# Shorter routing chain, the third expert's weights in the prompt's buffers, and matmuls of constants in TensorE's gaps

## The chip, the cores and the metric

One NeuronCore of a Trainium2 chip runs the whole program. The metric is device time in microseconds (us), the median over runs. Five engines run their own instruction streams, coupled by semaphores: TensorE (PE; its weight loads are shown apart as PEld), VectorE (DVE), ScalarE (ACT), GpSimd (POOL) and SyncE (SP). SP issues nearly all DMAs.

## The reference, cut to what matters

One layer of a hybrid decoder, all fp32: 512 prompt tokens, and 8 sequences of 8 new tokens with 4096 cached positions each. Attention and a pooling group come first, then the mixture of experts:

```python
g_prob = softmax(xf @ w_group + b_group); g_w, g_idx = top_k(g_prob, 1)          # 1 of 4 groups
e_in = (xf @ w_expert + b_expert).reshape(-1, 4, 8)[arange, g_idx[:, 0]]
e_top, e_loc = top_k(e_in, 2); weights = softmax(e_top) * g_w                     # 2 of its 8 experts
experts = g_idx * 8 + e_loc
y = sum over the two of weight * (silu(x @ w_gate[e]) * (x @ w_up[e])) @ w_down[e]
```

A token is 1024 wide, an expert 512, and there are 32 experts. Each of w_gate, w_up and w_down is 2048 KB per expert.

## The kernel before, in words

Data are kept transposed: 1024 features as 8 tiles (`KT`) of 128 partitions, tokens along the free axis. `hP` holds the prompt's normed input (8 tiles of 512 tokens), `hS` the 64 sample tokens; `qP`, `kP`, `vP` are the prompt's q, k and v and later scratch. `ring` is six slots of 2 MB, `wbuf` a seventh. `B[0..7]` are the PSUM banks.

**Attention.** The sample sequences are taken in four pairs (`pe_pair`). A pair scores 8 chunks of cached keys, then sums 8 chunks of values. Between chunks each engine calls a point `g`, 0 to 127 over the four pairs (96 to 111 are the last pair's key chunks, 112 to 127 its value chunks, two points to a chunk). Work of the prompt is put at these points by tables written by hand: `mix_at` (output projection, one of 8 tiles of four matmuls, L1549), `square2_at` and `sum2_at` (squares and their sums for the second norm), then at 121 to 125 the norm's sums, root, spread and scaling (DVE L1045), after which GpSimd adds the shift to all 8 tiles (L470). The key and value chunks pass through six buffers, and SP asks for a next one when TensorE has used one up (`kv_used`).

**Routing.** After the last pair TensorE projects the sample tokens (L1575, `mixS`), multiplies the prompt's tokens by the router's weights (`route_part`, L1581), turns the projected sample tokens back (L1586), forms the scores (L1595, L1603), and transposes all tokens into rows (`turn_tok`, L1613), which ScalarE copies and stores to `h2d` in HBM. DVE chooses group and experts for all five tiles of 128 tokens (`TT` = 5; the fifth is the sample's 64) by a chain of small operations (L1080 to L1116), in which each waits for the one ahead (`then`). It raises `hot`; TensorE ranks tokens within experts (L1619 to L1621); DVE works out rows and blocks (L1120 to L1154), raises `listed`, and counts overflow blocks (L1158 to L1167, `count_ready`). TensorE sums the lists of token rows (`list_sum`, L1637); DVE makes the table `tblS` of them (L1173 to L1177). GpSimd reads the block count, clears `Xg`, and gathers the first block's rows from `h2d` (L484).

**Experts.** There is a block of up to 64 tokens for each expert (32 blocks in this run). `pe_expert(i, p)` does block 2i + p: gate and up products (L1665, 64 matmuls), transposes of the next block's rows (L1651) and of the activations (L1675), down product (L1686, 16). `eslot[p]` holds gate, up and down weights of one expert for each parity p. `load_expert` (SP, L372) asks for a weight two blocks ahead as soon as TensorE has done with its slot (`gate_done`, `gate_up`, `down`). GpSimd scatters each result to `y2` in HBM (L520), which SP filled with zeros before (L385); the last block's result is joined from SBUF. At the end `y2` is read back, weighted, combined and stored.

**SP's order** behind the last value chunk: w_ada 10, gate 0, up 0, down 0, then behind `mixS` w_ada 11, down 1 and the fill of `y2`, then gate 1 and up 1 as the two last `ada_part` products on TensorE free their slots (L388, L390), then `load_expert(2, 0, 0)` and on.

## Time and profile before

| | us |
|---|---|
| median of 3 runs (1056.7 to 1057.4) | 1056.77 |
| the profiled execution | 1056.82 |
| its span | 1055.0 |
| TensorE busy, of the span | 873.8 (83%) |
| DVE, ACT, POOL busy | 251.9, 256.2, 118.3 |
| bytes moved by DMA | 406.60 MB, mean 385 GB/s |

Times in the profile count from the span's start. A DMA is shown by its issue and by the time from issue to landing. Matmul records come in pairs: an fp32 matmul is two of them. What follows "<-" is what an engine waited for. "POOL" rows are rough. A trace can lack a few per cent of the matmul records.

### The profile page before, as it was taken

The page shows a single profiled execution, that of the slowest core. Times are in us where ns is not written, and L with a number is a line of the kernel's source. Part 1 is how long each engine was busy: PE and PEld are TensorE (multiplying, and loading weights), DVE is VectorE, ACT ScalarE, POOL GpSimd, SP SyncE. Part 2 cuts the span into 40 slices and gives each one's busy share as a digit, 9 for nine tenths or more (in the row PEclk, how much of TensorE's full clock was granted, in tenths as well). Part 3 has the DMA queues.
Part 4 walks back from the last instruction along what each step waited for, and adds up shares of the span by engine and source line. Part 5 has one row for each costly group of instructions (what it writes and reads, how often), then busy time and mean ns, then how long its engine had stood idle before and what let it go on. Part 6 is the DMA issues. An engine that isn't in the chain of part 4 may idle for free. (4 is left out here: it accounts for less than half of the span.)

```text
span 1055.0 us, 18729 instructions
## 1 busy us (share of the span) xinstructions
PE 873.8 (83%) x7006; PEld 449.9 (43%) x7006; DVE 251.9 (24%) x668; ACT 256.2 (24%) x671; POOL 118.3 (11%) x184
## 2 busy tenths in 40 slices
PE   4999989989959889999759987777777777777784
PEld 2433455335413563355544444444434434334343
DVE  0431210446025455233710000000000000000008
ACT  3312333146223563242301110110110110111111
POOL 0000220000000000004122111111111111111110
PEclk9999989999969999999769999999999999999996
DMA  9988999999899899979989999999999999999975
GB/s 369 420 297 318 394 404 387 399 387 385 287 397 385 315 394 387 364 259 409 417 325 423 427 425 425 426 429 426 426 428 425 425 429 425 426 427 427 426 290 182
DMA packets 109712, 406.60 MB, mean 385 GB/s; under 512 B 16491, under 2 KB 21228, under 8 KB 94802
## 3 DMA queue, kind: packets, MB, share of 16 engines
q1 hardware_dynamic: 102514, 393.65, 94.0%
q0 software_dynamic: 5344, 9.26, 2.3%
q10 hardware_dynamic: 1792, 2.88, 0.7%
q8 instruction: 36, 0.59, 0.2%
q14 instruction: 26, 0.21, 0.1%
HBM read 393.60 MB, written 20.20 MB: 392 GB/s over the span
## 5 line engine op out<-in xcount | busy, mean ns | idle before, releaser
L1665 PE MATMUL bank<-ring,big 128*64 128x256 f32 x2048 | 235.3, 384 | 72.7 <-DMA ring<-in_w_up 42.3
L1665 PEld LDWEIGHTS bank<-ring,big 128*64 128x64 f32 x2048 | 148.9, 138 | 171.4 <-DMA ring<-in_w_up 54.1
L1686 PE MATMUL bank<-ring,big 128*64 128x512 f32 x512 | 116.9, 598 | 15.2 <-ACT big L837 15.2
L835 ACT ACTIVATE big<-bank 128x256 f32<-128x256 f32 x32 | 12.3, 385 | 387.1 <-PE bank L1665 387.1
L1198 DVE TENSOR_TENSOR big<-big,bank 128x256 f32<-128x256 f32 x32 | 13.5, 421 | 304.0 <-ACT big L835 304.0
L1485 PE MATMUL bank<-hP,ring 128*128 128x512 f32 x160 | 71.7, 601 | 0.0
L1373 PE MATMUL bank<-ring,part 128*32 128x512 f32 x432 | 60.1, 643 | 13.5 <-DMA ring<-in_kT 13.5
L1686 PEld LDWEIGHTS bank<-ring,big 128*64 128x64 f32 x512 | 34.5, 136 | 77.1 <-issue 54.3
L484 POOL DMA_INDIRECT big<-h2d,topi x35 | 36.9, 1055 | 262.7 <-PE bank L1651 260.2
L1380 PE MATMUL bank<-ring,big 128*32 128x128 f32 x1728 | 58.0, 283 | 4.6 <-DMA ring<-in_v 4.6
L1202 DVE COPY big<-bank 128x512 f32<-128x512 f32 x32 | 22.1, 691 | 150.9 <-PE bank L1686 150.9
L1380 PEld LDWEIGHTS bank<-ring,big 128*32 128x32 f32 x1728 | 46.6, 113 | 15.4 <-issue 12.8
L520 POOL DMA_INDIRECT y<-big,topi x31 | 31.9, 1028 | 138.7 <-DVE big L1202 138.7
L1485 PEld LDWEIGHTS bank<-hP,ring 128*128 128x128 f32 x160 | 29.8, 191 | 40.1 <-issue 39.9
L931 DVE CUSTOM_DVE_ANT_0 big<-bank,cst 128x256 f32<-128x256 f32 x64 | 24.5, 421 | 83.2 <-PE bank L1373 83.1
L661 ACT ACTIVATE big<-bank 128x256 f32<-128x256 f32 x64 | 23.9, 379 | 68.9 <-DVE bmax L931 68.8
L679 ACT ACTIVATE big<-big,ebias 128x256 f32<-128x256 f32 x64 | 31.7, 498 | 8.7 <-DVE ebias L954 8.6
L470 POOL TENSOR_SCALAR hP<-hP,modT 128x512 f32<-128x512 f32 x8 | 12.4, 1567 | 189.8 <-DVE hP L1045 189.8
L1541 PE MATMUL bank<-hP,ring 128*128 128x512 f32 x64 | 28.9, 597 | 1.7 <-DVE ring L1003 1.7
L672 ACT ACTIVATE big<-bank 128x512 f32<-128x512 f32 x32 | 18.8, 588 | 44.0 <-PE bank L1404 43.9
L1549 PE MATMUL bank<-hP,ring 128*128 128x512 f32 x64 | 29.3, 604 | 0.0
L1651 PE MATMUL bank<-cst,big 128*128 128x128 f32 x132 | 22.1, 291 | 8.4 <-DMA big<-h2d,topi 8.4
(324 smaller groups left out, 926.4 us busy)
## 6 DMA issues: line engine op xcount, KB each, us to landing
ring<-in_w_gate SPq DMA_DIRECT2D x32, 2048.0 KB, 27.3
ring<-in_w_up SPq DMA_DIRECT2D x32, 2048.0 KB, 27.5
ring<-in_w_down SPq DMA_DIRECT2D x32, 2048.0 KB, 27.3
ring<-in_kT SPq DMA_DIRECT2D x216, 256.0 KB, 8.3
ring<-in_v SPq DMA_DIRECT2D x216, 256.0 KB, 5.6
ring<-in_w_ada SPq DMA_DIRECT2D x12, 2048.0 KB, 13.8
wbuf<-in_kT SPq DMA_DIRECT2D x40, 256.0 KB, 8.3
wbuf<-in_v SPq DMA_DIRECT2D x40, 256.0 KB, 8.2
```

The source lines that it names most:

```text
L484: pool.indirect_dma_start(Xg[p], None, h2d, bass.IndirectOffsetOnAxis(gix[p][:, :], 0), bounds_check=2 * NT - 1, oob_is_err=False).then_in ...
L520: pool.indirect_dma_start(y2, bass.IndirectOffsetOnAxis(six[p][:, :], 0), Yo[p], None, bounds_check=4 * NT - 1, oob_is_err=False)\
L661: ins = act.activation(unused[2 * (c % 4) + n], B[c % 2][:, BLK * n:BLK * (n + 1)], ACT.Copy, accum_out=gsum[:, 2 * c + n:2 * c + n + 1])
L679: act.activation(L[:, BLK * n:BLK * (n + 1)], L[:, BLK * n:BLK * (n + 1)], ACT.Exp, bias=ebias[:, n:n + 1], accum_out=esum[:, n:n + 1]).th ...
L931: ins = dve.tensor_tensor_reduce(L[:, CH * c + BLK * n:CH * c + BLK * (n + 1)], B[c % 2][:, BLK * n:BLK * (n + 1)], C["jbias"], 1.0, FLOOR ...
L1373: last = pe.matmul(B[c % 2][32 * j:32 * j + 32, :], qst[:, i, j, :], k_at(x)[:, :, j, :], start=i == 0, stop=i == 1)
L1380: last = pe.matmul(B[4][32 * j:32 * j + 32, 128 * i:128 * i + 128], p[:, 32 * j:32 * j + 32], rhs[:, 128 * j:128 * j + 128], start=first, ...
L1485: last = pe.matmul(zbank[m][:, :], zw[:, k, 128 * m:128 * m + 128], hP[:, k, :], start=k == 0, stop=k == KT - 1)
L1541: last = pe.matmul(B[5 + m % 2][:, :], wo[0][:, k, 128 * m:128 * m + 128], mP[:, k, :], start=k == 0, stop=k == 3)
L1549: last = pe.matmul(B[5 + m % 2][:, :], wo[1][:, k, 128 * m:128 * m + 128], mP[:, 4 + k, :], start=k == 0, stop=k == 3)
L1665: last = pe.matmul(B[1 + w][64 * f:64 * f + 64, 0:256], xv[:, c, h, :], wv[:, k, 256 * f:256 * f + 256], start=k == 0, stop=k == KT - 1)
L1686: last = pe.matmul(B[4 + p][64 * h:64 * h + 64, :], av[:, c, f, :], wv[:, k, 512 * h:512 * h + 512], start=k == 0, stop=k == FF // 128 - 1)
```

## The change

1. SP no longer fills `y2`. GpSimd scatters zeros to the rows of the last block alone, whose results are not scattered, and SP waits for that at the end.
2. Gate and up weights of expert 2 are loaded into `hP` and into `qP` with `kP`, behind `h2_turn` 8 and `weights_summed`; the loads behind them are reordered (gate 4 and up 4 take expert 0's slots, down 4 waits for the third down product), and TensorE's first two pairs of blocks stand outside its loop. Scratch that lay in `hP` moves to `vP` and `kP`.
3. `mix_at`, `square2_at` and `sum2_at` are drawn together; the second norm stands three points earlier (`NORM2` = 118). ScalarE adds the shift to tiles 0 to 3, GpSimd to 4 to 7. The route products stand at points 126 and 127, and the prompt's scores are formed inside the last pair. Token transposes stand between the steps of the sample's chain.
4. DVE chooses in two parts, `choose(0, 4)` for the prompt ahead of the sample's chain and `choose(4, 5)` behind it. Six operations on ten columns become four.
5. `keep_busy(n)` multiplies constants into `B[4]`: four times ahead of the wait for `listed`, four ahead of that for `count_ready`, three behind the second list sum.

```diff
             sp.dma_start(eslot[1][2], wd[1]).then_inc(e_full[1][2], 16)
-            sp.wait_ge(s["zeroed"], 5)
-            sp.dma_start(y2.rearrange("(p j) n -> p j n", p=128), zeros.unsqueeze(1).to_broadcast([128, 4 * NT // 128, 512]))\
-                .then_inc(s["filled"], 16)
             sp.wait_ge(s["ada_part"], 11)
             sp.dma_start(eslot[1][0], wg[1]).then_inc(e_full[1][0], 16)
...
+            sp.wait_ge(s["h2_turn"], 8)
+            sp.dma_start(hP[:, :, :].rearrange("p k n -> p (k n)"), wg[2]).then_inc(extra_full[0], 16)
+            sp.wait_ge(s["weights_summed"], 1)
+            for h, half in enumerate((qP, kP)):
+                sp.dma_start(half[:, :, :].rearrange("p k n -> p (k n)"), wu[2][:, 2048 * h:2048 * h + 2048]).then_inc(extra_full[1], 16)
+            sp.wait_ge(s["gate_done"], 1)
+            sp.dma_start(eslot[0][0], wg[4]).then_inc(e_full[0][0], 16)
+            sp.wait_ge(s["gate_up"], 1)
+            sp.dma_start(eslot[0][1], wu[4]).then_inc(e_full[0][1], 16)
+            sp.wait_ge(s["down"], 1)
+            sp.dma_start(eslot[0][2], wd[2]).then_inc(e_full[0][2], 16)
+            load_expert(3, 1, 1)
+            sp.wait_ge(s["down"], 3)
+            sp.dma_start(eslot[0][2], wd[4]).then_inc(e_full[0][2], 16)
+            load_expert(5, 1, 3)
+            with sp.Fori(3, NE // 2 - 1) as i:
...
-            for k in range(KT):
+            for k in range(4, KT):
...
                 gather(n % 2)
+            pool.sem_inc(s["settle"], 1)
+            pool.tensor_copy(zix, tblS[:, 1, ds(2 * n_last + 1, 1)]).then_inc(s["placed"], 1)
+            pool.wait_ge(s["placed"], 6 + NT // 64)
+            pool.indirect_dma_start(y2, bass.IndirectOffsetOnAxis(zix, 0), zeros, None, bounds_check=4 * NT - 1, oob_is_err=False)\
+                .then_inc(s["zero_rows"], 16)
...
-            pool.wait_ge(s["filled"], 32)
...
-        mix_at = {107: (0,), 109: (1,), 110: (2,), 111: (3, 4), 113: (5,), 116: (6,), 119: (7,)}
-        square2_at = {108: 0, 110: 1, 111: 2, 112: 3, 113: 4, 114: 5, 117: 6, 120: 7}
-        sum2_at = {110: 0, 112: 1, 113: 2, 114: 3, 115: 4, 116: 5, 118: 6, 120: 7}
+        mix_at = {107: (0,), 108: (1,), 109: (2,), 111: (3, 4), 112: (5,), 114: (6,), 116: (7,)}
+        square2_at = {108: 0, 109: 1, 110: 2, 112: 3, 113: 4, 114: 5, 115: 6, 117: 7}
+        sum2_at = {109: 0, 110: 1, 112: 2, 113: 3, 114: 4, 115: 5, 116: 6, 117: 7}
+        NORM2 = 118
+        shift_at = {NORM2 + 5: (0, 1), NORM2 + 6: (2, 3)}
+        route_at = {126: (0, 1, 2, 3), 127: (4, 5, 6, 7)}
...
+                for k in shift_at.get(g, ()):
+                    act.wait_ge(s["h_scaled2"], k + 1)
+                    act.activation(hP[:, k, :], hP[:, k, :], ACT.Identity, bias=modT[:, 3 * KT + k, 0:1]).then_inc(s["h2_shifted"], 1)
+                if g == 127:
+                    act.wait_ge(s["route_parts"], 1)
+                    act.activation(zr[:, 0:NP], B[6][:, :], ACT.Copy).then_inc(s["route_copied"], 1)
...
+            def toks_out(a, b):
+                for t in range(a, b):
+                    tok_out(t)
+                    if t % 2:
+                        tok_store(t // 2)
+            toks_out(0, 2)
+            act.wait_ge(s["res1S"], 2)
+            act.wait_ge(s["stored"], 5 * 16)
+            act.activation(sqS, xS, ACT.Square).then_inc(s["sqS_done"], 1)
+            toks_out(2, 4)
+            act.wait_ge(s["sumS_out"], 1)
+            act.activation(rS, B[2][:, NS:2 * NS], ACT.Sqrt, scale=1.0 / D, bias=C["eps"]).then_inc(s["rootS"], 1)
+            toks_out(4, 6)
+            act.wait_ge(s["routeS"], 1)
+            act.activation(zr[:, NP:NT], B[7][:, 0:NS], ACT.Copy).then_inc(s["routeS_copied"], 1)
+            toks_out(6, 10)
...
+            def choose(t0, t1):
+
+                N, ts, xs = t1 - t0, slice(t0, t1), slice(2 * t0, 2 * t1)
+                then(dve.tensor_copy(lg8[:, ts, 0:4], lg[:, ts, 0:4]))
+                for t in range(t0, t1):
+                    ins = dve.max(gtop[:, t, :], lg8[:, t, :])
+                then(ins)
...
+                                              ALU.mult, ALU.add))
+                then(dve.tensor_tensor(hotv[:, xs, :], C["iota"][:, 0:NE].unsqueeze(1).to_broadcast([128, 2 * N, 32]),
+                                       ek[:, xs].unsqueeze(2).to_broadcast([128, 2 * N, 32]), ALU.is_equal))
+                then(dve.tensor_tensor(hotm[:, ts, :], h4[:, ts, 0, :], h4[:, ts, 1, :], ALU.add))
+                if t1 == TT:
+                    then(dve.tensor_tensor(hotm[:, ts, :], hotm[:, ts, :], C["valid"][:, ts].unsqueeze(2).to_broadcast([128, N, 32]), ALU.mult))
+                for t in range(t0, t1):
+                    then(dve.tensor_tensor(cnt[:, t + 1, :], cnt[:, t, :], hotm[:, t, :], ALU.add))
+            dve.wait_ge(s["route_scores"], 1)
+            then(dve.tensor_tensor(lg[:, 0:TT - 1, :], B[5][:, 0:(TT - 1) * 36].rearrange("p (t n) -> p t n", n=36),
+                                   brt[:, :].unsqueeze(1).to_broadcast([128, TT - 1, 36]), ALU.add))
+            choose(0, TT - 1)
             dve.wait_ge(s["mixS_turned"], 1)
...
             then(dve.tensor_tensor(ost, ost, bno, ALU.add))
-            then(dve.tensor_tensor(ost, ost, ek, ALU.subtract))
-            then(dve.tensor_tensor(ost, ost, far, ALU.mult))
-            then(dve.tensor_tensor(blk_, ost, ek, ALU.add))
-
-            blk2 = blk_.rearrange("p (t k) -> p t k", k=2)
-            then(dve.scalar_tensor_tensor(blk2, blk2, 1.0, C["valid"].unsqueeze(2).to_broadcast([128, TT, 2]), ALU.add, ALU.mult))
+            then(dve.scalar_tensor_tensor(ost, bno, 1.0, ost, ALU.is_ge, ALU.mult))
+            then(dve.scalar_tensor_tensor(blk_, ost, 1.0, ek, ALU.add, ALU.add))
+
+            last_ = blk_[:, 2 * TT - 2:2 * TT]
+            then(dve.tensor_tensor(last_, last_, C["valid"][:, TT - 1:TT].to_broadcast([128, 2]), ALU.mult))
...
+                if pr == 3:
+                    pe.wait_ge(s["route_copied"], 1)
+                    for t in range(4):
+                        last = pe.matmul(B[5][:, 36 * t:36 * t + 36], zr[:, 128 * t:128 * t + 128], halves, start=True, stop=True)
+                    last.then_inc(s["route_scores"], 1)
...
-                if g == 123:
+                if g in route_at:
+                    for k in route_at[g]:
+                        last = route_part(k)
+                    if k == KT - 1:
+                        last.then_inc(s["route_parts"], 1)
...
                 last.then_inc(s["h2_turn"], 1)
-            for t in range(10):
+            turn_tok(0)
+            pe.wait_ge(s["mixS_copied"], 1)
+            for c in range(4):
+                last = pe.transpose(B[3][:, 128 * c:128 * c + 128], zoS[:, 128 * c:128 * c + 128], C["ident"])
+            last.then_inc(s["mixS_turned"], 1)
+            for t in range(1, 4):
+                turn_tok(t)
+            pe.wait_ge(s["sumS_ready"], 1)
...
+                last = pe.matmul(B[7][64 * h:64 * h + 64, 0:NS], wrt[:, k, :], hS[:, k, :], start=k < 2, stop=k >= KT - 2)
+            last.then_inc(s["routeS"], 1)
+            turn_tok(6)
+            pe.wait_ge(s["routeS_copied"], 1)
...
+            def keep_busy(n):
+                for _ in range(n):
+                    pe.matmul(B[4][:, :], C["ident"], C["causal"], start=True, stop=True)
+
...
+            keep_busy(4)
             pe.wait_ge(s["listed"], 1)
             list_sum(B[5], 1).then_inc(s["lists_summed"], 1)
...
+            keep_busy(4)
             pe.wait_ge(s["count_ready"], 1)
             n_last = pe.value_load(nint[0:1, 3 + NOV:4 + NOV], min_val=NE // 2 - 1, max_val=MAXBLK // 2 - 1)
             pe.wait_ge(s["weights_listed"], 1)
             list_sum(B[3], 2).then_inc(s["weights_summed"], 1)
+            keep_busy(3)
...
+                    parts = [wv[:, k, :] for k in range(KT)]
+                    if p or i is first_pair:
+                        pe.wait_ge(e_full[p][w], 16 * i + 16)
+                    elif i is second_pair:
+                        pe.wait_ge(extra_full[w], 16 + 16 * w)
+                        parts = [(qP, kP)[k // 4][:, k % 4, :] if w else hP[:, k, :] for k in range(KT)]
+                    else:
+                        pe.wait_ge(e_full[p][w], 16 * i)
                     for k in range(KT):
...
                         last = pe.matmul(B[4 + p][64 * h:64 * h + 64, :], av[:, c, f, :], wv[:, k, 512 * h:512 * h + 512],
                                          start=k == 0, stop=k == FF // 128 - 1)
                 last.then_inc(s["down"], 1)
-            with pe.Fori(0, n_last) as i:
+            for i in (first_pair, second_pair):
+                for p in range(2):
+                    pe_expert(i, p)
+            with pe.Fori(2, n_last) as i:
```

## Rows read from the trace of the kernel before

**Rows 1.** The page: DMA share in tenths over 40 slices, and the chain's shares.

```profile
DMA  9988999999899899979989999999999999999975
...
DMA 35%; PE 11%; DVE 2%; ACT 1%; issue 0%; POOL 0%; POOLq 0%; DVEq 0%
```

**Rows 2.** Windows: length, busy by engine, TensorE's clock, DMA share, GB/s.

```profile
452.00:458.00 6.00, 6.00 (x82) 3.99 (x81) 1.81 (x3) 4.50 (x15) 0.00 (x0) 1.00 0.07 12
...
509.00:547.00 38.00, 22.82 (x189) 16.41 (x190) 18.77 (x85) 10.23 (x19) 6.26 (x11) 0.63 0.98 392
547.00:549.32 2.32, 2.32 (x22) 1.51 (x20) 0.00 (x0) 0.00 (x0) 0.00 (x0) 0.93 0.01 2
549.32:560.00 10.68, 9.85 (x74) 5.10 (x72) 1.11 (x2) 1.26 (x3) 1.45 (x3) 1.00 0.92 362
560.00:1014.00 454.00, 358.33 (x2580) 189.31 (x2578) 33.95 (x61) 56.96 (x105) 75.14 (x123) 1.00 1.01 425
```

**Rows 3.** The chain that ended last: start, us, what.

```profile
532.08 9.60 DMA big<-h2d,topi
...
991.01 26.11 DMA ring<-in_w_up
```

**Rows 4.** SP's timeline: issue, us, line, what is moved.

```profile
499.72 0.64 SPq L385 DMA_DIRECT2D y<-uxr  x1
...
549.32 0.34 SPq L372 DMA_DIRECT2D ring<-in_w_gate  x1
...
582.97 0.33 SPq L372 DMA_DIRECT2D ring<-in_w_down  x1
```

**Rows 5.** TensorE's timeline: start, us, line, shapes, records, idle before.

```profile
472.93 3.70 PE L1549 MATMUL bank<-hP,ring 128*128 128x512 f32 x8
...
493.37 0.33 PE L1421 MATMUL bank<-cst,big 128*128 128x128 f32 x1 [1.39 <-ACT big L693]
...
494.44 3.65 PE L1575 MATMUL bank<-ring,hS 128*64 128x512 f32 x16 [0.64 <-ACT hS L699]
...
499.47 2.80 PE L1581 MATMUL bank<-hP,uxr 128*64 128x512 f32 x12
...
503.47 1.03 PE L1595 MATMUL bank<-uxr 128*128 128x36 f32 x8
...
515.94 0.44 PE L1619 MATMUL bank<-vP,ones 128*128 128x160 f32 x2
...
525.28 2.38 PE L1637 MATMUL bank<-kP,vP 128*64 128x50 f32 x40 [3.94 <-DVE kP L1154]
...
543.67 8.92 PE L1665 MATMUL bank<-ring,big 128*64 128x256 f32 x64 [0.77 <-ACT big L831]
...
557.93 7.08 PE L1665 MATMUL bank<-ring,big 128*64 128x256 f32 x64
...
570.34 7.08 PE L1665 MATMUL bank<-ring,big 128*64 128x256 f32 x64
```

**Rows 6.** DVE's timeline, choice and lists.

```profile
507.86 0.31 DVE L1080 TENSOR_TENSOR qP<-bank,uxr 128x144 f32<-128x144 f32 x1 [1.02 <-PE bank L1603]
...
514.15 1.10 DVE L1116 TENSOR_TENSOR vP<-vP,qP 128x32 f32<-128x32 f32 x5
...
521.75 0.17 DVE L1141 TENSOR_SCALAR qP<-qP 128x10 f32<-128x10 f32 x1
...
527.88 0.17 DVE L1167 CAST nint<-qP 1x18 int32<-1x18 f32 x1
```

**Rows 7.** GpSimd's timeline: shifts of the prompt, clearing before the gather.

```profile
488.06 12.38 POOL L470 TENSOR_SCALAR hP<-hP,modT 128x512 f32<-128x512 f32 x8 [189.78 <-DVE hP L1045]
...
529.68 0.53 POOL L491 MEMSET big<- 128x512 f32 x1 [25.28 <-issue]
```

**Rows 8.** DMA issues of the whole run: engine, count, KB each, median us to landing.

```profile
y<-uxr SPq DMA_DIRECT2D x1, 4608.0 KB, 36.2
...
big<-h2d,topi POOLq DMA_INDIRECT x35, 8.2
```

More of the change, by code:

```diff
@@ L111, in build_kernel @@
         late_parts = [part[:, 256:512], mS[:, 0:4, :].rearrange("p k t -> p (k t)")]
[L112 removed]
+        last_parts = [kP[:, 3, 256 * h:256 * h + 256] for h in range(2)]
         wpool = hP[:, 4, :].rearrange("p (g n) -> p g n", g=4)
@@ L150, in build_kernel @@
         y_scat = [sem(f"y_scattered{i}") for i in range(2)]
+        extra_full = [sem(f"extra_full{i}") for i in range(2)]
         e_full = [[sem(f"e_full{p}{i}") for i in range(3)] for p in range(2)]
@@ L1034, in prompt_softmax @@
                     norm_coef(dve, then, g2, 4)
-                if g == 122:
+                    then(dve.tensor_tensor(halves, C["ident"][:, 0:36], C["ident"][:, 64:100], ALU.add))
+                if g == NORM2 + 1:
                     dve.wait_ge(s["rooted2"], 1)
@@ L1051, in _ @@
                 dve_pair(pr, both)
-            then(dve.tensor_tensor(halves, C["ident"][:, 0:36], C["ident"][:, 64:100], ALU.add))
+            dve.wait_ge(s["stored"], 5 * 16)
+            then(dve.memset(lg8, OFF))
+            then(dve.memset(lg, 0.0))
+            then(dve.memset(cnt, 0.0))
+            then(dve.memset(tblS[:, :, MAXBLK:MAXBLK + 3], 0))
+            ek2 = ek.rearrange("p (t k) -> p t k", k=2)
+            hotv = hot.rearrange("p (x e) -> p x e", e=32)
+            h4 = hot.rearrange("p (t k e) -> p t k e", t=TT, k=2)
@@ L1082, in _ @@
-            then(dve.tensor_tensor(lg[0:NS, TT - 1, :], B[4][0:NS, (TT - 1) * 36:TT * 36], brt[0:NS, :], ALU.add))
-            then(dve.tensor_copy(lg8[:, :, 0:4], lg[:, :, 0:4]))
-            for t in range(TT):
-                ins = dve.max(gtop[:, t, :], lg8[:, t, :])
-            then(ins)
-            for t in range(TT):
-                ins = dve.max_index(gidx[:, t, :], gtop[:, t, :], lg8[:, t, :])
-            then(ins)
-            then(dve.tensor_copy(gif, gidx[:, :, 0]))
+            dve.wait_ge(s["route_scoresS"], 1)
@@ L1095, in _ @@
-            g4 = gtmp.rearrange("p (t g e) -> p t g e", t=TT, g=4)
-            then(dve.tensor_tensor(g4, lg[:, :, 4:36].rearrange("p t (g e) -> p t g e", g=4),
-                                   goh.unsqueeze(3).to_broadcast([128, TT, 4, 8]), ALU.mult))
-            then(dve.tensor_reduce(ein, g4.rearrange("p t g e -> p t e g"), AX.X, ALU.add))
-            for t in range(TT):
-                ins = dve.max(etop[:, t, :], ein[:, t, :])
-            then(ins)
-            for t in range(TT):
-                ins = dve.max_index(eidx[:, t, :], etop[:, t, :], ein[:, t, :])
@@ L1112, in _ @@
-            h4 = hot.rearrange("p (t k e) -> p t k e", t=TT, k=2)
-            then(dve.tensor_tensor(hotm, h4[:, :, 0, :], h4[:, :, 1, :], ALU.add))
-            then(dve.tensor_tensor(hotm, hotm, C["valid"].unsqueeze(2).to_broadcast([128, TT, 32]), ALU.mult))
-            for t in range(TT):
-                then(dve.tensor_tensor(cnt[:, t + 1, :], cnt[:, t, :], hotm[:, t, :], ALU.add))
-            dve.sem_inc(s["hot"], 1)
+            dve.tensor_tensor(edif, etop[:, :, 1], etop[:, :, 0], ALU.subtract).then_inc(s["g_exp_in"], 1)
```

120 lines of the change are left out of this document (51 added, 69 removed).

## The prediction, made before the changed kernel ran

> **What bounds the kernel now.** I read the page first. DMA is near full in nearly every slice, and the chain that ended last is mostly DMA [rows 1]. The windows then give the rate. From 560 to 1014 us the queues are full and move 425 GB/s, while before them the queues stand nearly empty at 547 to 549.3 and, earlier, at 452 to 458 [rows 2]. The chain of waits shows where the end is made: the last expert's up weights are issued at 991.01 and land 26.11 us later, at 1017.12 [rows 3]. What follows (last products, combination, stores) takes 1055.0 - 1017.1 = 37.9 us and is not touched. So the time is: when the steady stream of expert loads starts, plus the loads in it, plus 37.9 us. TensorE, 83% busy on the page, is no bound in that stretch. One expert block costs it 570.34 - 557.93 = 12.41 us from start to start while its weights are at hand [rows 5], and three loads cost more, as follows.
>
> **Price of a load.** The first streamed load is issued at 549.32 [rows 4]; the window behind it, 10.68 us long, moves 362 GB/s against 425 [rows 2], so 1.6 us are lost to the restart and the stream counts from 550.9. From there to 1017.12 lie 89 loads (gate, up and down of experts 2 to 30, and gate and up of 31): 466.2 / 89 = 5.24 us each, gathers and scatters included. A block's three loads are 15.7 us against 12.4 us of TensorE.
>
> **The fill.** SP's write of zeros over y2, 4608 KB [rows 8], goes away: 4.72 MB / 425 GB/s = 11.1 us of queue. One scatter of 128 rows takes its place in POOL's queue, 0.26 MB or 0.6 us, in a stretch where POOL waits for TensorE anyway; SP's wait for it at the very end is met 400 us early.
>
> **The third expert's gate and up.** They go out behind the second expert's. The queue before ended at 547.0 (full from 509, share 0.98 [rows 2]). Without the fill and with two more loads (2.10 MB, 4.9 us each bare) it ends at 547.0 - 11.1 + 9.9 = 545.8. The reordering of the output projection adds to that: its fifth tile now stands ahead of the second V chunk, and a tile is 3.70 us [rows 5], so a V buffer is asked for that much later, in the stretch where the queue has just been empty (452 to 458 [rows 2]). It may lose between nothing and 3.7 us of queue; I take 1.7, as the buffer asked for before it covers part: 547.5. That is still ahead of the next request, so the loads are hidden under the routing chain. If that cover were gone they would cost 2 x 5.24 = 10.5 us.
>
> **What is late next.** After them SP asks for gate 4 (when block 0's gate product is done, 549.32 before [rows 4]), up 4, down 2, and the three of expert 3: six loads, 6 x 5.24 = 31.4 us. Then it waits for the third down product before it may load down 4, because the slot is block 2's. In the trace that product frees its slot at 582.97 [rows 4]. Six loads from 550.9 end at 582.3; so the queue runs dry and restarts at 582.97 + 1.6 = 584.6. Behind that wait 81 loads remain to the last up: 584.6 + 81 x 5.24 = 1009.0 (with 5.238 unrounded, 1008.9). Against 1017.1 this is 8.2 us earlier, if the first expert starts when it does now. Every microsecond X by which it starts earlier moves 549.32 and 582.97 alike: gain = 8.2 + X, until X reaches about 6 and the queue itself (547.5 + 31.4 = 578.9, against 584.6 - X) sets the pace.
>
> **X, the routing chain.** The order on each engine has to be followed.
> (a) *Norm and route products earlier.* The sums move three points up (121 to 118). TensorE is gapless there, so what is put ahead of the sample's output projection pushes it. The route products (16 records in all, of which 12 take 2.80 us: 3.8 us) and the score products (1.03 us) now come before it, plus 0.6 us for ScalarE's copy between them; 1.4 us of present idle before the last transposes is filled [rows 5]. The projection ends at 494.44 + 3.65 + 4.0 = 502.1 instead of 498.1. The route products should not wait themselves: GpSimd's shifts are 12.38 / 8 = 1.55 us each [rows 7], four of them remain, scaling reaches the fifth tile at about 487.0, so they end near 493.2, and TensorE asks for the last four at about 493.9. That margin is thin.
> (b) *Sample chain.* From the projection's end to the scores in DVE was 507.86 - 498.09 = 9.8 us [rows 5, 6]. Token transposes now fill its gaps on TensorE and their copies on ScalarE; each can hold the chain by a part of a copy or by nothing. I take 9.9: scores at 512.0.
> (c) *Choice.* From 507.86 to 515.25 the choice takes 7.4 us for all five tiles [rows 6]. Four tiles (5.8 us by the same operations) run while DVE would wait for the projection. The score products end 4.5 us before the projection (3.65 us of it, and 0.9 of transposes and copy), at 497.6, so the four tiles end at 503.4, just as the transposed projection arrives. The fifth costs 16 small operations at 0.2 to 0.28 us, start to start: 3.4 us. Done at 515.4. The rank products before started at 515.94, since TensorE still turned tokens [rows 5]; now it has turned nearly all. Earlier by 0.5 us.
> (d) *List operations.* Six operations of ten columns become four, 0.2 us apiece [rows 6]: 0.4 us. `count_ready` comes 0.9 us earlier, and GpSimd's value load, two memsets and first gather follow it [rows 7].
> (e) *First gather.* It took 9.60 us [rows 3] beside the fill; all 35 gathers have a median of 8.2 [rows 8]. Between 0 and 1.4 us, I take 0.7.
> (f) *Matmuls of constants.* One is two records of a 512 column tile, 3.70 / 4 = 0.92 us [rows 5]; four are 3.7 us and stand in a gap of 3.94 us before the list sums [rows 5], so they end about when the lists are ready and may add up to 0.3 us. The sums themselves run 2.38 us at the lower clock, 1.2 GHz, and would be about 1.2 us faster at 2.4 GHz, but DVE is then busy with the overflow count until 528.05 [rows 6] and takes the lists only after it. Worth nothing. The middle four end near 531 and leave the second list sum at about 533; up 2, which waits for it, is not reached by the queue before 541, so nothing. The last three end at about 536, and TensorE then stands 4 to 5 us for the gather; before, in such a gap of 8.4 us, the clock had gone (mean 0.63 over 509 to 547 [rows 2]). Bounds for the first block: nothing, or the whole 8.92 - 7.08 = 1.8 us [rows 5]. I take nothing, since the row of 3.94 us idle is followed by a product at the low clock.
> Sum: X = 0.5 + 0.4 + 0.7 = 1.6, bounds -1.5 (ScalarE or GpSimd holds a, b or c by a copy each) and +4 (b and c fully hidden, e and f at their best).
>
> By the Trainium skill's page TensorE: Matmul & The Clock Gate, section "What's actually happening", the low clock is the default and activity releases it; by that rule alone the constants would buy the 1.8 us (rival 5). The trace agrees that idle TensorE falls to the lower level, and it shows idle left in front of the first expert that the constants do not fill. By the Trainium skill's page DMA: Bandwidth & Descriptors, section "Anatomy of one DMA", a transfer has a fixed cost of about 2.0 us; put in place of my 1.6 us for the restart it would make the time 0.4 us more. This trace has 1.6.
>
> **Sum.** The profiled execution took 1056.82 us for a span of 1055.0, and the median of three is 1056.77, so they are one. 1056.8 - 8.2 - 1.6 = 1047.0.
>
> **Rivals.**
> 1. *The stream never runs dry.* The routing ends 4 to 6 us earlier, or the clock is held as well: hole and fill are both won, up to 8.2 + 6 = 14 us. For it: so much of the choice is moved off. Against: the same products push the sample chain by 4.0 us. 1041.5 to 1045, about 1043.5. Chance 0.17.
> 2. *Routing later than now.* Route products wait for GpSimd at point 127, or token copies on ScalarE stand before the sample's root: X of -1 to -4. 1049.5 to 1053, about 1051. Chance 0.20.
> 3. *Slower.* The products at points 126 and 127 stand on the V chunks' path: a long wait for the shifts there holds the last buffer release, down 0, w_ada 11 and the sample chain together. Each microsecond costs one; it decides from X = -8.2, the first expert's gate done after 557.5. Had the norm not come earlier, GpSimd would end at 500.4 and X be about -5, so it takes more than that. Priced at 12 us late: 1060.5. Chance 0.04.
> 4. *The change doesn't do what it says*: SP's order puts the two loads where the queue is full, and the fill's 11 us only widen the hole. Then 8.2 disappears and X alone is left, within 0.2% of before. That 549.3 comes after a hole [rows 2], and the queue's end at 547.5, speak against it. 1055.2. Chance 0.03.
> 5. *The clock stays up.* The last constants keep TensorE at 2.4 GHz over the gap to the first expert, whose 64 products then take 7.08 us and not 8.92: 1.8 us more, 1045.2. Against it, the idle of 4 to 5 us left there. Chance 0.06. (It is the mechanism of the Trainium skill's clock gate section named above.)
> The forecast has 0.50, with a range of its own of 1045 to 1049.5.
>
> **How the numbers follow.** The range takes in most of rivals 1 and 2, through the bounds of X: 8.2 + 4 gives 1044.6 and a little of rival 1 beyond, 8.2 - 1.5 gives 1050.1: 1042.5 to 1051. About 0.2% (2.1 us) is what a measurement of this kernel can tell from no change. Faster by more than that: forecast, rivals 1, 2 and 5: 0.93. Within it: 0.03. Slower: 0.04.
>
> **What would show each step.** The changed profile should have no y<-uxr write; gate 4 issued at 547 to 549; a queue nearly without a hole there but a dip of one or two microseconds at about 581, in front of down 4; the sample's projection ending at about 502; ranks at about 515.4; the first gather issued near 531.2, landing in 8 to 9.6 us; the first expert's 64 products still near 8.9 us; last up landing at about 1007.3. It is wrong if the count of lists comes more than 2 us from 527.1, if the dip at 581 is absent, or if a load costs other than 5.24 us.

## The result, and the profile after

The changed kernel takes 1052.17 us (median of 7 runs, 1051.05 to 1054.34) against 1057.40 for the kernel before on the same chip (7 runs, 1056.68 to 1058.87): ratio 0.9959, 95% interval 0.9947 to 0.9971. It is faster, and by half of what was forecast: the profiled execution (1052.23 us, span 1050.4) gained 4.6 us where 9.8 were expected. The forecast of 1047.0 was missed by 5.2 us, and the measured time lies above the range's end of 1051.0.

The windows of the changed kernel, in the columns of [rows 2], show the structure that was forecast, at later times:

```profile
509.00:544.00 35.00, 23.45 (x184) 12.98 (x180) 16.02 (x62) 5.41 (x12) 3.66 (x6) 0.84 1.00 422
544.00:552.00 8.00, 6.47 (x38) 3.97 (x40) 0.00 (x0) 1.88 (x2) 3.75 (x7) 0.61 0.16 54
...
584.00:586.00 2.00, 2.00 (x14) 0.79 (x12) 0.00 (x0) 0.00 (x0) 0.00 (x0) 1.00 0.46 176
586.00:588.00 2.00, 2.00 (x22) 1.36 (x20) 0.69 (x1) 0.00 (x0) 0.43 (x1) 1.00 0.70 143
560.00:1010.00 450.00, 360.76 (x2608) 191.27 (x2606) 34.66 (x62) 56.92 (x105) 75.74 (x124) 1.00 1.00 422
```

The queue is full to 544, and the dip that the wait for the third down product leaves is there, at 584 to 588. But a hole of 8 us has stayed in front of the first streamed load, where almost none was expected. SP's timeline dates it, and the chain (start, us, what) dates the end, as in [rows 3, 4]:

```profile
552.12 0.33 SPq L398 DMA_DIRECT2D ring<-in_w_gate  x1
...
585.90 0.33 SPq L405 DMA_DIRECT2D ring<-in_w_down  x1
```

```profile
538.04 6.67 DMA big<-h2d,topi
...
986.38 26.15 DMA ring<-in_w_up
```

Gate 4 goes out at 552.12, not at 547 to 549; that is 2.8 us *later* than the first streamed load before (549.32), so X is -2.8 instead of +1.6. From there on the sum holds: down 4 is asked for at 585.90, and 585.90 + 1.6 + 81 x 5.24 = 1011.9, where the last up landed at 1012.53. So the miss is made before 552.

TensorE's and DVE's timelines (columns of [rows 5, 6]) do not show it:

```profile
496.74 3.65 PE L1632 MATMUL bank<-ring,hS 128*64 128x512 f32 x16 [0.63 <-ACT hS L723]
...
514.58 0.54 PE L1669 MATMUL bank<-vP,ones 128*128 128x160 f32 x2 [1.30 <-DVEq L1156]
...
531.26 2.84 PE L1686 MATMUL bank<-cst 128*128 128x512 f32 x6
544.84 1.08 PE L1708 MATMUL bank<-cst,big 128*128 128x128 f32 x4 [10.74 <-DMA big<-h2d,topi]
546.61 8.92 PE L1731 MATMUL bank<-ring,big 128*64 128x256 f32 x64 [0.69 <-ACT big L864]
```

```profile
510.93 0.19 DVE L1154 TENSOR_TENSOR qP<-bank,uxr 64x36 f32<-64x36 f32 x1 [2.62 <-PE bank L1664]
...
526.22 0.17 DVE L1207 CAST nint<-qP 1x18 int32<-1x18 f32 x1
```

The projection ends at 500.4 (forecast 502.1), ranks start at 514.6 (515.4), the count is out at 526.4 (527.1). The count is 1.7 us *earlier* than before, as it should be. GpSimd then does not follow it. Its rows [rows 7] are now:

```profile
535.80 0.52 POOL L508 MEMSET big<- 128x512 f32 x1 [31.21 <-DMA h2d<-big]
...
538.04 1.26 POOL L501 DMA_INDIRECT big<-h2d,topi  x1 [0.90 <-POOL topi L506]
```

The clearing stood at 529.68 before, and now at 535.80, 9.4 us behind the count, released by a DMA: the last of the five stores of the token rows to `h2d`, from which the gather reads. They are issued *earlier* than before (502.85 to 514.08, before 510.29 to 516.92), and land later. The DMA view of 500 to 540 us says with what they shared (queue: packets, MB, share of 16 engines; then issue, KB, median us to landing; q1 is SP's queue, q10 ScalarE's). First before, then after:

```profile
q1 hardware_dynamic: 2961, 14.03, 86.4%
q10 hardware_dynamic: 656, 2.36, 14.5%
...
y<-uxr SPq DMA_DIRECT2D x1, 4608.0 KB, 36.2
h2d<-big ACTq DMA_DIRECT2D x4, 512.0 KB, 9.9
...
h2d<-big ACTq DMA_DIRECT2D x1, 256.0 KB, 10.0
```

```profile
q1 hardware_dynamic: 1048, 14.66, 85.9%
q10 hardware_dynamic: 656, 2.36, 14.5%
...
h2d<-big ACTq DMA_DIRECT2D x4, 512.0 KB, 16.3
...
h2d<-big ACTq DMA_DIRECT2D x1, 256.0 KB, 21.7
```

ScalarE's queue moves the same bytes as before and SP's nearly the same (14.66 for 14.03 MB). But with the fill gone, SP's queue moves them in 1048 packets of 14 KB on average; with it they were 2961 of 4.7 KB. One by one the stores landed in 10.8, 14.5, 18.2, 19.9 and 21.7 us, before all in 9.7 to 10.0.

How the two queues share shows in the packets of each while both have work. First the changed kernel from 508 to 534 us, then the kernel before from 518 to 524, when the fill's 2 KB rows were moving:

```profile
q1 hardware_dynamic: 618, 8.90, 80.1%
q10 hardware_dynamic: 615, 2.20, 20.8%
```

```profile
q10 hardware_dynamic: 423, 1.54, 62.7%
q1 hardware_dynamic: 425, 0.93, 39.5%
```

The queues take turns packet for packet, 618 to 615 and 425 to 423. So the stores get a fifth of the bytes beside rows of 16 KB, and 62% beside the fill. A store of 0.52 MB at a fifth of 428 GB/s takes 6.1 us; those that stand behind one another landed 6.1 to 6.6 us apart (519.8, 526.4, 532.5), and the half one 3.3 us behind them.

### The profile page after: what moved, and what is told of

The parts are those of the page before. It is cut to its first block and busy times, and to the rows that moved or that the text cites. A ratio compares the mean times of both kernels' runs of the same rounds, so it can differ in the third digit from the quotient of the medians.

```text
span 1050.4 us, 18770 instructions
## 1 busy us (share of the span) xinstructions
PE 880.1 (84%) x7028; PEld 448.6 (43%) x7028; DVE 253.6 (24%) x675; ACT 261.1 (25%) x677; POOL 113.5 (11%) x182
## 5 line engine op out<-in xcount | busy, mean ns | idle before, releaser
L1731 PE MATMUL bank<-ring,big 128*64 128x256 f32 x1984 | 227.7, 384 | 66.2 <-DMA ring<-in_w_up 38.7
L1731 PEld LDWEIGHTS bank<-ring,big 128*64 128x64 f32 x1984 | 144.2, 138 | 161.2 <-DMA ring<-in_w_up 49.7
L1238 DVE TENSOR_TENSOR big<-big,bank 128x256 f32<-128x256 f32 x32 | 13.5, 421 | 301.5 <-ACT big L868 301.5
L1752 PEld LDWEIGHTS bank<-ring,big 128*64 128x64 f32 x512 | 34.1, 136 | 77.4 <-issue 54.6
L501 POOL DMA_INDIRECT big<-h2d,topi x35 | 36.9, 1053 | 253.2 <-PE bank L1708 250.7
L1601 PE MATMUL bank<-hP,ring 128*128 128x512 f32 x64 | 29.3, 604 | 0.0
L1413 PEld LDWEIGHTS bank<-ring,part 128*32 128x32 f32 x432 | 10.3, 113 | 43.6 <-issue 22.8
L1533 PE MATMUL bank<-ring,hP 128*128 128x512 f32 x64 | 28.5, 599 | 0.0
```

Source lines behind the costliest of these rows:

```text
L501: pool.indirect_dma_start(Xg[p], None, h2d, bass.IndirectOffsetOnAxis(gix[p][:, :], 0), bounds_check=2 * NT - 1, oob_is_err=False).then_in ...
L1413: last = pe.matmul(B[c % 2][32 * j:32 * j + 32, :], qst[:, i, j, :], k_at(x)[:, :, j, :], start=i == 0, stop=i == 1)
L1533: last = pe.matmul(zbank[m][:, :], hP[:, k, 128 * m:128 * m + 128], zw[:, k, :], start=k == 0, stop=k == KT - 1)
L1601: last = pe.matmul(B[5 + m % 2][:, :], wo[1][:, k, 128 * m:128 * m + 128], mP[:, 4 + k, :], start=k == 0, stop=k == 3)
L1731: last = pe.matmul(B[1 + w][64 * f:64 * f + 64, 0:256], xv[:, c, h, :], parts[k][:, 256 * f:256 * f + 256], start=k == 0, stop=k == KT - 1)
L1752: last = pe.matmul(B[4 + p][64 * h:64 * h + 64, :], av[:, c, f, :], wv[:, k, 512 * h:512 * h + 512], start=k == 0, stop=k == FF // 128 - 1)
```

## The experiments

**Theory.** Stores and weights take turns packet by packet. Beside rows of 16 KB (weights) a store of 4 KB rows crawls, beside the fill's 2 KB rows it does not; the fill held the stores' time down. **Rivals:** ScalarE issued them badly; the gather or the list chain is what is late; the loads of the third expert get in the way. The trace of the changed kernel speaks against the last: gate 1 and up 1 landed at 530.0 and 535.5, the third expert's gate, which stands behind them in the queue, at 540.4, and the last store at 535.8. The stores had crawled before the third expert's rows had their turn.

The times, all from the profiled executions except the last column (us; "projection" is the end of the sample's output projection, from which the routing chain counts; "gate" is the first streamed load, gate 4, or gate 2 where there is no third expert):

| | projection | gather issued | landed | gate asked | last up landed | median of runs |
|---|---|---|---|---|---|---|
| before | 498.1 | 532.1 | 541.7 | 549.3 | 1017.1 | 1056.1 to 1057.4 |
| after | 500.4 | 538.0 | 544.7 | 552.1 | 1012.5 | 1052.17 |
| e1_before_nofill | 497.0 | 534.3 | 537.5 | 545.1 | 1012.8 | 1052.50 |
| e2_store_on_sp | 500.9 | 530.1 | 538.4 | 545.9 | 1006.2 | 1046.42 |
| e3_small_rows | 500.5 | 536.1 | 542.3 | 547.5 | 1007.7 | 1047.38 |
| e4_fill_back | 498.6 | 528.8 | 539.8 | 547.4 | 1011.0 | 1052.33 |
| e5_hold_clock | 500.2 | 529.4 | 537.8 | 542.9 | 1003.3 | 1042.81 |
| e6_no_constants | 498.9 | 528.1 | 536.5 | 544.1 | 1004.6 | 1047.25 |
| e7_no_third_expert | 504.2 | 533.5 | 540.4 | 548.6 | 1016.6 | 1052.99 |
| e8_choice_late | 499.1 | 532.4 | 540.9 | 547.5 | 1007.9 | 1048.21 |
| e9_rows_and_clock | 501.6 | 530.9 | 537.4 | 542.6 | 1004.6 | 1042.98 |

One execution stands up to 3.3 us from the median of its kernel, and the attention stage ends at different times from one to the next. Where that matters below, times are counted from the projection's end: from there to the first gather's issue it is 29.2 to 29.3 us in each of e2, e5, e6, e7 and e9. The medians are of few runs (4 where no other number is given), e1 to e4 ran on one chip, e5 to e8 on another and e9 on a third. The kernel before gave 1056.05 to 1057.40 us on the chips, so a difference of a microsecond or two between these groups is not settled.

**e1_before_nofill**: the kernel before without the fill, with the one zero scatter.

```diff
-            sp.dma_start(y2.rearrange(...), zeros.unsqueeze(1).to_broadcast(...)).then_inc(s["filled"], 16)
```

> The kernel before, with the fill of y2 taken out and the one scatter of zeros of the changed kernel put in; nothing else. Theory P (packets: the token stores of ScalarE's queue take turns with SP's queue packet by packet, so they crawl beside the 16 KB rows of weights and ran well beside the 2 KB rows of the fill): the last token store lands 14 to 17 us after its issue instead of 10.0, GpSimd clears Xg at 531 to 534 instead of 529.7, gate 2 is asked for at 551 to 554, and the time is 1058 to 1061, later than before although 4.7 MB less are moved. Rival B (bytes: what is queued ahead decides): the stores land as before or sooner, and since the first expert sets the stream the time is that of before, 1056 to 1057.

Measured: 1052.50 us (10 runs), ratio 0.9964, interval 0.9948 to 0.9980. The mechanism came as expected and the time did not.

```profile
531.94 0.52 POOL L490 MEMSET big<- 128x512 f32 x1 [28.61 <-DMA h2d<-big]
...
534.34 1.27 POOL L483 DMA_INDIRECT big<-h2d,topi  x1 [1.06 <-issue]
```

In a kernel with the old routing chain, taking only the fill away makes the last store land in 16.1 us, and GpSimd waits for it where it had waited for nothing late; the gather is issued 2.3 us later (3.3 counted from the projection). But SP's queue had then run empty (0.66 of 510 to 545), and the gather landed in 3.2 us instead of 9.6. The first four stores landed in 7.3 to 8.8 us, as SP's queue ran low until gate 1 was asked for at 517.55. The last did not have to be so late by equal turns: most of ScalarE's packets had gone by 522, and some 45 trickled until 532. Why is open. The gather's time, which the forecast took as nearly a constant, belongs to what else is in the queues; here it gave back more than the stores took.

**e2_store_on_sp**: the changed kernel, its five stores issued by SP in the queue of the weights, ahead of gate 1.

```diff
             sp.dma_start(eslot[1][2], wd[1]).then_inc(e_full[1][2], 16)
+            for t in range(TT):
+                sp.wait_ge(s["h2_out"], 2 * t + 2)
+                sp.dma_start(h2d[...], h2tok[0:r, t, :]).then_inc(s["h2_stored"], 16)
             sp.wait_ge(s["ada_part"], 11)
```

> The changed kernel with the five token stores issued by SP, in its own queue ahead of gate 1, instead of by ScalarE. Theory P: they no longer take turns with weight rows; last store landed by 527, Xg cleared from 528.1, first gather issued at 530.4 and landed by 539, gate 4 asked for near 546, last up landing near 1006.5, time 1046 (6 us under the changed kernel). Rival D (the wait for the stores is not what sets the first expert): clearing still near 536, time within 1 us of the changed kernel.

Measured: 1046.42 us, ratio 0.9913 (0.9896 to 0.9930), 5.7 us off the changed kernel with the same bytes and the same computation.

```profile
527.83 0.52 POOL L513 MEMSET big<- 128x512 f32 x1 [22.73 <-DMA h2d<-big]
```

```profile
545.85 0.33 SPq L403 DMA_DIRECT2D ring<-in_w_gate  x1
```

The clearing comes 8 us earlier, and gate 4 is asked for 6.3 us earlier. The last store still releases the clearing, but lands at 527.5, 0.6 us behind the count (526.9). The time is near the forecast's 1047.0, once the wait that it had not seen is all but gone; that the totals agree so well is in part luck, as gate 4 went out 1.9 us sooner than forecast and the last up landed only 1.1 sooner. ScalarE's issues were not what was late: SP issued the five at 503.35 to 514.50, no earlier than ScalarE had (502.85 to 514.08).

**e3_small_rows**: the changed kernel, stores where they were; the five loads beside them (w_ada 11, down 1, gate 1, up 1, gate 2) are cut into four column quarters each, so that their rows are 4 KB.

```diff
+            def in_four(dst, src, done, part):
+                for c in range(4):
+                    sp.dma_start(dst[:, 1024 * c:1024 * c + 1024], src[:, 1024 * c:1024 * c + 1024]).then_inc(done if c == 3 else part, 16)
```

> The changed kernel with w_ada 11, down 1, gate 1, up 1 and gate 2 each loaded as four column quarters, so rows of 4 KB instead of 16 KB; bytes, order and the stores' queue stay. Theory P: the stores get near half of the engines and each lands in 10 to 13 us, the last by 528; gather issued at 530.4 to 532; time 1046 to 1048. Rival B (bytes ahead decide, not the size of a row): the last store still needs 20 us or more, time 1052.

Measured: 1047.38 us (5 runs), ratio 0.9930 (0.9906 to 0.9954). Bytes and order are the same, only the size of the packets and the number of issues have changed, and the stores land in 9.6, 9.7, 9.4, 7.3 and 7.3 us. That is the direct test of the theory:

```profile
q1 hardware_dynamic: 3096, 14.01, 85.8%
q10 hardware_dynamic: 656, 2.36, 14.4%
...
h2d<-big ACTq DMA_DIRECT2D x4, 512.0 KB, 9.5
h2d<-big ACTq DMA_DIRECT2D x1, 256.0 KB, 7.3
```

```profile
527.48 0.52 POOL L513 MEMSET big<- 128x512 f32 x1 [22.74 <-DVEq L1213]
...
535.00 0.19 POOL L511 COPY topi<-tblS 128x1 uint32<-128x1 uint32 x1 [6.54 <-DVEq L1224]
```

Equal turns cut both ways: what the stores gained the weights lost. w_ada 11 landed at 521.7 instead of 517.7, TensorE's product with it stands ahead of the list sum, and the table of rows came at 535.0. The wait has moved from the stores to the table. A good part of it is the constants' own: DVE had the lists ready at 523.7, TensorE reached them at 527.0, and went through four products of constants first.

```profile
527.03 5.21 PE L1692 MATMUL bank<-cst 128*128 128x512 f32 x8
```

So the gather was issued at 536.1, and not at 530.4 to 532 as expected, and the time came as expected all the same. What made up for it: the gather landed in 6.2 us instead of 8.2 in e2, 0.29 us behind the last constants, and the first expert's 64 products took 7.13 us (see e5). e3 shows the stores' landing cleanly; its time is the sum of several effects.

**e4_fill_back**: the changed kernel with the fill again, without the zero scatter.

```diff
+            sp.dma_start(y2.rearrange(...), zeros.unsqueeze(1).to_broadcast(...)).then_inc(s["filled"], 16)
```

> The changed kernel with SP's fill of y2 back in its old place and the scatter of zeros out. Theory P: the fill's 2 KB rows let the stores through again, last store landing about 10 us after issue (by 527), first gather issued near 531 instead of 538. The queue is 11 us longer and ends near 557, so it now sets the pace: six loads from there end at 588, last up near 1014, time 1053 to 1055. Rival B: more bytes, so the last store lands 22 us or more after issue, gather at 538 or later, time 1055 or more.

Measured: 1052.33 us (7 runs), ratio 0.9971 (0.9960 to 0.9982): the same as without it, and a little under the 1053 to 1055 expected. The queue moves 4.7 MB more and never runs dry:

```profile
546.00:548.00 2.00, 2.00 (x22) 1.26 (x18) 0.00 (x0) 0.00 (x0) 0.00 (x0) 1.00 1.01 420
579.00:583.00 4.00, 4.00 (x30) 1.99 (x28) 0.69 (x1) 0.00 (x0) 0.20 (x1) 1.00 1.01 421
583.00:587.00 4.00, 4.00 (x42) 2.63 (x40) 0.00 (x0) 0.00 (x0) 1.02 (x2) 1.00 1.02 431
```

The stores land in 11.2, 14.8, 17.3, 13.5 and 13.8 us, the last at 526.2 as expected (535.8 without the fill), the clearing starts at 526.32, and gate 4 is asked for at 547.4; but then the queue is behind, and the last up lands at 1011.0 against 1012.5. So in the changed kernel the removal of the fill, 11.1 us of queue, earned nothing: it became the hole of 544 to 552.

Why not 10 us, as in the kernel before? Down 1 stands ahead of the fill in SP's queue, and landed only at 523.3. The stores are issued 4.5 to 9.2 us earlier than in the kernel before (501.1 to 512.4), so the first of them still meet rows of 16 KB: from 506 to 520 SP's queue moves 322 packets of 4.72 MB beside ScalarE's 324, and only from 520 to 524 is it 267 packets of 0.63 MB beside 265. The change has thus done two things to the stores, it moved them ahead into the company of long rows, and it took away the short rows that came next.

**e5_hold_clock**: e2 with seven products of constants (fourteen records) behind the second list sum instead of three.

```diff
-            keep_busy(3)
+            keep_busy(7)
```

> The kernel with the stores on SP's queue, with seven matmuls of constants and not three behind the second list sum. They end near 538, just ahead of the first gather's landing (538.4). Theory H: the clock is then still at 2.4 GHz when the first expert starts, its 64 gate and up records take 7.1 us and not 9.0, the gate product is done 1.7 to 2 us sooner, and the whole run is 1.8 us shorter: 1044.6. Rival: the clock falls anyway in the one or two idle microseconds, or the constants hold up the transposes: first expert still 8.9 to 9.0, time 1046.4 or a little more.

Measured: 1042.81 us (1042.57 to 1043.04), ratio 0.9864 (0.9847 to 0.9880). The direction is as expected, and the median lies 1.8 us below the 1044.6 expected. First e2, then e5:

```profile
531.42 2.84 PE L1689 MATMUL bank<-cst 128*128 128x512 f32 x6
538.49 1.08 PE L1711 MATMUL bank<-cst,big 128*128 128x128 f32 x4 [4.22 <-DMA big<-h2d,topi]
540.26 9.00 PE L1734 MATMUL bank<-ring,big 128*64 128x256 f32 x64 [0.69 <-ACT big L867]
```

```profile
530.72 6.28 PE L1689 MATMUL bank<-cst 128*128 128x512 f32 x14
537.90 0.63 PE L1711 MATMUL bank<-cst,big 128*128 128x128 f32 x4 [0.91 <-DMA big<-h2d,topi]
539.22 7.13 PE L1734 MATMUL bank<-ring,big 128*64 128x256 f32 x64 [0.69 <-ACT big L867]
```

With 0.91 us of idle before the gather lands instead of 4.22, the transposes take 0.63 us and not 1.08, and the 64 products of the first expert 7.13 us and not 9.00. The granted clock is 1.00 throughout (2.4 GHz) from 530 to 546; in e2 it is 0.54 from 537 to 540 and 0.50 (1.2 GHz) to 542. From landing to gate request it is 5.2 us against 7.5, and from the projection to the last up 2.1 us less than in e2 and 2.5 less than in e6. The medians differ by more, 3.6 us from e2 and 4.4 from e6, which ran on the same chip. The traces account for some 2.3 us; the rest is not accounted for.

**e6_no_constants**: e2 without any `keep_busy`.

```diff
-            keep_busy(4)
...
-            keep_busy(4)
...
-            keep_busy(3)
```

> The kernel with the stores on SP's queue, with all eleven matmuls of constants left out. By the prediction they are worth nothing: list sums back at 2.4 us each instead of 1.4, the table of rows still waits for DVE's count, first gather still issued near 530, time 1046.4 within 0.5. Rival: the longer list sum reaches past DVE's count, or the last columns do, and the first gather is 1 to 2 us later: 1047.5 to 1048.5.

Measured: 1047.25 us, ratio 0.9908 (0.9892 to 0.9925), like e2 within the runs' spread. The list sums take 2.38 us instead of 1.37, and from the projection to the gather's issue it is 29.2 us in both: no later. As the change places and counts them, the constants buy nothing measurable; with four more behind the second list sum (e5) they do.

**e7_no_third_expert**: e2 with the loads of expert 2 in their old place and the old order behind them.

```diff
-            sp.dma_start(hP[...], wg[2]).then_inc(extra_full[0], 16)
...
-            with sp.Fori(3, NE // 2 - 1) as i:
+            with sp.Fori(1, NE // 2 - 1) as i:
```

> The kernel with the stores on SP's queue, with gate 2 and up 2 no longer loaded into the prompt's buffers; the loads stand in the order of the kernel before. By the prediction's model the two loads are worth 10.5 us less the restart at the third down product, that is 8.2 less 0 as the first expert stands. But with the queue empty from about 536 the first gather should land 2 to 3 us sooner, as it did when the fill alone was taken out. Gate 2 asked for at 543 to 545, last up 89 loads of 5.24 us later at 1011 to 1013, time 1051 to 1053. Rival (the extra loads are hidden but given back at the wait for the third down product): time within 2 us of 1046.4.

Measured: 1052.99 us (8 runs), ratio 0.9954 (0.9936 to 0.9971), as expected. By the medians the third expert's loads are worth 6.6 us, and by the traces, from the projection to the last up, 7.0; the forecast gave them 8.2 (two loads less 1.6 of restart and 0.7 of the wait). The profiled execution is a late one (projection ended at 504.2, time 1056.26); from gate 2 to the last up it again counts (1016.6 - 548.6 - 1.6) / 89 = 5.24 us a load.

**e8_choice_late**: e2 with one `choose(0, TT)` for all five tiles behind the sample's chain.

```diff
-            choose(0, TT - 1)
...
-            choose(TT - 1, TT)
+            choose(0, TT)
```

> The kernel with the stores on SP's queue, with the choice for all five tiles behind the sample's chain, as before the change; all else of the routing stays. The choice then costs 7.4 us there and not 3.4, so the rank products start 3.5 to 4 us later (near 518.5), the first gather is issued near 534, and the time is 1049.5 to 1050.5. Rival (the choice was hidden, or the later gather lands sooner in an emptier queue): 1046.4 to 1048.

Measured: 1048.21 us, ratio 0.9924 (0.9905 to 0.9943): 1.8 us over e2, not 3.1 to 4.1.

```profile
516.62 0.90 PE L1671 MATMUL bank<-vP,ones 128*128 128x160 f32 x2 [4.78 <-DVEq L1158]
```

Counted from the projection the ranks start 3.4 us later than in e2, the first gather is issued 4.1 later, and gate 4 and the last up come 3.5 later, as expected of the chain. Some of the delay is given back because the constants now end nearer to the gather's landing (idle 3.12 us, 4.22 in e2). That the medians differ by 1.8 us only is not clear of the spread, for the intervals of e2 and e8 overlap: the split choice is worth 1.8 to 3.5 us once the stores are not late.

**e9_rows_and_clock**: stores on SP's queue, gate 1, up 1 and gate 2 in quarters, and five products of constants behind the second list sum (three in the change, seven in e5).

```diff
-            sp.dma_start(eslot[1][0], wg[1]).then_inc(e_full[1][0], 16)
+            in_four(eslot[1][0], wg[1], e_full[1][0], parts3[1])
...
-            keep_busy(3)
+            keep_busy(5)
```

> Kernel: the five token stores on SP's queue ahead of gate 1, and gate 1, up 1 and gate 2 each loaded as four column quarters (4 KB rows), with five constants products instead of three behind the second list sum. Theory (the gather's time is set by the packets it takes turns with): the first gather, issued at about 529.4, lands in 5 to 6.5 us instead of 8.3; the constants then end just ahead of it, the first expert takes 7.1, gate 4 is asked for at 541 to 542, and the whole takes 1040.5 to 1042.5. Rival (the gather's latency is its own, or the smaller rows cost the queue as much as they give): the gather still takes 8 us or more, the constants end too early, the first expert takes about 9, and the whole is 1043 or above.

Measured: 1042.98 us (1041.81 to 1044.28), ratio 0.9871 (0.9854 to 0.9889). The gather landed in 6.49 us instead of 8.4 in e5, the constants ended 0.75 us ahead of it, and the first expert took 7.13. Gate 4 was asked for at 542.58, 1.8 us sooner than in e5 counted from the projection. Yet the time is still that of e5, and above the 1040.5 to 1042.5 expected. The windows say why, e5 first:

```profile
575.00:577.00 2.00, 2.00 (x14) 0.78 (x12) 0.18 (x1) 0.00 (x0) 0.00 (x0) 1.00 0.81 336
577.00:579.00 2.00, 2.00 (x22) 1.35 (x20) 0.51 (x1) 0.00 (x0) 0.62 (x1) 1.00 0.85 238
```

```profile
575.00:577.00 2.00, 2.00 (x16) 0.87 (x14) 0.53 (x1) 0.00 (x0) 0.00 (x0) 1.00 1.00 418
577.00:579.00 2.00, 2.00 (x22) 1.33 (x20) 0.16 (x1) 0.00 (x0) 0.97 (x1) 1.00 0.96 377
```

e5 still has a shallow dip where down 4 is waited for, e9 next to none. Down 4 was asked for at 576.36; 576.36 + 1.6 + 424.4 would end at 1002.4, and the last up landed at 1004.6. From the projection the last up lands 503.0 us later, and 503.2 in e5. The queue has become the pace, the point at which the forecast said that X stops paying. The two are the best versions measured, 13 to 14 us below the kernel before.

## Why the prediction was wrong

- **The step that failed is the end of (d)**: "`count_ready` comes 0.9 us earlier, and GpSimd's value load, two memsets and first gather follow it". The memsets wait for `h2_stored` too. In the kernel before that wait ended in time (last landing 526.9, count 528.05), with 1.1 us to spare, and the forecast did not cost it. The count came 1.7 us earlier, more than said, and GpSimd started 6.1 us *later*. X was -2.8, not +1.6. e2 and e3 shorten the stores' landing in two different ways and give 1046.42 and 1047.38, the second with other waits in play.
- **Why it was not costed**: the part on the fill counted the bytes it takes away (11.1 us of queue), and not whose cover it was. The fill's rows in the DMA view have 2 KB, and the stores' 10 us stood beside them. What the stores would share the engines with instead was rows of 16 KB throughout, also because the change issues them 2.8 to 7.4 us earlier. The Trainium skill's page DMA: Bandwidth & Descriptors, section "Queues, rings and completion order", says that a DMA engine goes round its queues and takes a whole packet from one before it turns to the next; this case agrees (615 packets of the stores' queue beside 618 of SP's while both had work; last landings of 21.7 us beside packets of 14 KB on average, and at most 9.7 beside 4.5 KB).
- **Rival 2 came in its size** (X of -1 to -4, about 1051) and by neither of its causes: the route products waited for nothing (TensorE is busy without a gap from 476 to 495, though GpSimd's shifts ended only 0.2 us ahead of the last four of them), and the token copies did not hold the chain.
- **(a), (b), (c)**: 500.4 for 502.1, scores 510.9 for 512.0, choice of four tiles ended 501.9 for 503.4, ranks 514.6 for 515.4. All a little early; at the ranks 0.8 us more than forecast. e8 puts the split choice at 1.8 to 3.5 us once the stores are not late; in the changed kernel it was all behind the stores' wait.
- **(e) was mis-sized and of the wrong kind.** "Between 0 and 1.4 us": the gather took 6.67 us, 2.9 less than before. Over the runs it took 3.2 (empty queue) to 11.0 us (full queue with the fill). It gave back part of the miss: issue 6.8 us later than forecast, landing 4.6.
- **(f) held for the constants as placed** (e6), at 8.92 us for the first expert in the changed kernel. That more of them hold the clock (e5) is rival 5's mechanism. The forecast priced it at 1.8, from the 64 products alone; with the transposes in front of them it is 2.3 in the traces. Where TensorE comes late, as in e3, they also cost: 5.2 us ahead of lists that were ready.
- **The third expert and the fill.** The load's price (5.24), six loads and then the wait, the dip, 81 loads behind it and the tail of 37.9 us all held; 8.2 - 2.8 = 5.4 against 4.6 measured, the rest being 0.6 over 81 loads. The 8.2 belong to two expert loads less (e7: 6.6 to 7.0); e4 shows the fill's 11.1 us of queue without worth here.
- **The range** reached X = -1.5, "ScalarE or GpSimd holds a, b or c by a copy each". It was bounded by the engines alone; no transfer was in it. The hole's length was read right, and what would end it was not.

That the stores, and not something that moved with them, cost the 5 us is shown by e2, where only their queue changes, and their landing by e3 and e4. Left open: why the last store of e1 took 16.1 us, why the median of e5 gained more than its trace accounts for, why the attention stage ends up to some us apart between executions, and what the earlier norm and the shorter list operations are worth by themselves, which no run takes out alone. The 2.0 us from the Trainium skill's page DMA: Bandwidth & Descriptors, section "Anatomy of one DMA", is given there for transfers that GpSimd issues, and the restart is one of SP's queue; over 81 loads a difference of 0.4 us is not told apart here.

## What to carry to other kernels

A transfer that is removed takes its packets' size away as well as its bytes: look up who ran beside it on another queue and what waits for that one. A small store that something waits for lands late beside large rows; put it ahead of them in their own queue, or cut the rows, and see who loses the turns. Matmuls that are to hold the clock must run until the work arrives: here an end four microseconds short was worth nothing, one short nearly all; and ahead of work that may already be ready they stand in its way.

## What the runs showed of the hardware

- Two queues with work took turns nearly packet for packet, whatever the packets' size: 618 of SP's beside 615 of ScalarE's with rows of 16 KB (changed kernel, 508 to 534), 425 beside 423 with the 2 KB fill (before, 518 to 524), 594 beside 542 with rows of 4 KB (e3, 510 to 520).
- Five stores of 4 KB rows (2.36 MB) on one queue, beside weights on another: landing in 7.3 to 9.7 us beside 4 KB rows, 9.7 to 10.0 with the 2 KB fill, 10.8 to 21.7 beside 16 KB rows, at the same total of 412 to 426 GB/s.
- An indirect gather of 128 rows took 3.2 us with the queues empty, and 6.2 to 6.7, 8.2 to 8.5, 9.6 and 11.0 us with them full.
- TensorE's granted clock stayed at 2.4 GHz over gaps of 0.29, 0.75 and 0.91 us (e3, e9, e5: the first expert's products 7.13 us). Behind gaps of 2.95 and 3.12 us they took 9.51 and 8.61 (e7, e8), behind one of 4.22 us 9.00, behind one of 10.74 us 8.92.
